# Routed experts in passes of 128 rows, with several experts side by side in TensorE's column groups

## The diff under test

The expert stage works on 48 passes of 128 rows instead of 64 experts of 96 rows. Four experts share three passes. The stationary operand of a matmul is 32 or 64 columns of xgT (or hT), the moving operand the weights of that part's expert, and the output the same rows of the PSUM bank. The loop is unrolled. The ring has six slots for gate and up, five for down. Routing loads five experts ahead; the sixth's gate and up are loaded at the start of the expert stage, as the shared expert's gate and up lie in that slot until then. The rows of down are dealt out so that a partition reads one piece of 8 KB. Both halves of the embedding gate are loaded within the expert stage, and the finish stage keeps 18 gathered rows in place of 12. The rounds for experts with more than 96 tokens keep the old form in a function of their own.

```diff
-EXPERT_RING = 4
+EXPERT_RING = 6
+DOWN_RING = 5
+LATE_RING = 4
...
-    sh_gu, sh_dn = sb("sh_gu", [P, 8, 512]), sb("sh_dn", [P, 2, 1024])
+    sh_gu = keep["w_gu"][:, EXPERT_RING - 1].rearrange("p a k n -> p (a k n)").rearrange("p (k n) -> p k n", k=8)
+    sh_dn = sb("sh_dn", [P, 2, 1024])
...
-        for j in range(EXPERT_RING):
+        for j in range(DOWN_RING):
...
-            (keep["w_dn"][:, j, :, :], W["exp_w_down"][layer].rearrange("e (k p) n -> e p k n", p=P)[e])]
+            (keep["w_dn"][:, j if d is None else d, :, :], W["exp_w_down"][layer].rearrange("e (p k) n -> e p k n", p=P)[e])]
...
+PASSES = 48
+
+
+def pass_parts(p):
+
+    first, e = p % 3, 4 * (p // 3)
+    if first == 0:
+        return [(e, 0, 32), (e, 32, 32), (e, 64, 32), (e + 1, 96, 32)]
+    if first == 1:
+        return [(e + 1, 0, 64), (e + 2, 64, 64)]
+    return [(e + 2, 0, 32), (e + 3, 32, 32), (e + 3, 64, 32), (e + 3, 96, 32)]
...
+        for dst, src in expert_weights(W, layer, keep, R - 1, R - 1, 0)[0:2]:
+            sp.dma_start(dst, src).then_inc(gu_in[R - 1], 16)
+        for p in range(PASSES):
+            done = [e for e in range(n_exp) if last_pass(e) == p]
+            if done:
+                sp.wait_ge(gu_full, p + 1)
+            for e in done:
+                if e + R < n_exp:
+                    for dst, src in expert_weights(W, layer, keep, e + R, e % R, 0)[0:2]:
+                        sp.dma_start(dst, src).then_inc(gu_in[e % R], 16)
+                elif e + R < n_exp + 2:
+                    half = e + R - n_exp
+                    sp.dma_start(keep["ple_gate"][half], ple_gate[:, :, 512 * half:512 * half + 512]).then_inc(ple_in, 16)
+            sp.wait_ge(y_full[1], p + 1)
+            for e in done:
+                if e + D < n_exp:
+                    dst, src = expert_weights(W, layer, keep, e + D, 0, e % D)[2]
+                    sp.dma_start(dst, src).then_inc(dn_in[e % D], 16)
+            for n in range(2):
+                sp.wait_ge(y_copied[n], p + 1)
+            sp.dma_start(y_rows[p * P:(p + 1) * P], y[:, p % 2, :]).then_inc(y_stored[p % 2], 16)
...
+        def gate_up(p):
+            b = p % 2
+            for e in sorted({part[0] for part in pass_parts(p)}):
+                if (e + 1) // R:
+                    pe.wait_ge(gu_in[e % R], 32 * ((e + 1) // R))
+            if p >= 2:
+                pe.wait_ge(h_ready, p - 1)
+            for k in range(8):
+                if k % 4 == 0:
+                    pe.wait_ge(x_copied[k // 4], p + 1)
+                for e, c, n in pass_parts(p):
+                    ins = pe.matmul(bg[b][c:c + n, :].rearrange("p (a n) -> p a n", a=2), xgT[:, b, k, c:c + n], w_gu[:, e % R, :, k, :],
+                                    start=k == 0, stop=k == 7)
+            ins.then_inc(gu_full, 1)
...
+            for n in range(2):
+                if p:
+                    pe.wait_ge(y_copied[n], p)
+                for k in range(2):
+                    for e, c, m in pass_parts(p):
+                        ins = pe.matmul(by[n][c:c + m, :], hT[:, k, c:c + m], w_dn[:, e % D, k, 512 * n:512 * n + 512], start=k == 0, stop=k == 1)
+                ins.then_inc(y_full[n], 1)
...
-    NB = 12
+    NB = 18
...
-        load(ple_gate[1][:, :, :], W["ple_gate_w"][layer].rearrange("(p k) n -> p k n", p=P)[:, :, 512:1024], ple_gate_in)
```

More of the change, by code:

```diff
@@ L1802, in build_more_rounds @@
             with nc.If(most > r * SLOTS):
-                phase(nc, build_experts, T, layer, W, keep, r)
+                phase(nc, build_late_round, T, layer, W, keep, r)
                 phase(nc, build_combination, T, keep)
@@ L1812, in build_more_rounds, with expert_weights, build_late_round @@
     nc.all_engine_barrier()
-def expert_weights(W, layer, keep, e, j):
+def expert_weights(W, layer, keep, e, j, d=None):
     return [(keep["w_gu"][:, j, 0, :, :], W["exp_w_gate"][layer].rearrange("e (p k) n -> e p k n", p=P)[e]),
             (keep["w_gu"][:, j, 1, :, :], W["exp_w_up"][layer].rearrange("e (p k) n -> e p k n", p=P)[e]),
-            (keep["w_dn"][:, j, :, :], W["exp_w_down"][layer].rearrange("e (k p) n -> e p k n", p=P)[e])]
-def build_experts(nc, ctx, T, layer, W, keep, r, sem):
+            (keep["w_dn"][:, j if d is None else d, :, :], W["exp_w_down"][layer].rearrange("e (p k) n -> e p k n", p=P)[e])]
+def build_late_round(nc, ctx, T, layer, W, keep, r, sem):
     n_exp = W["exp_w_gate"].shape[1]
-    R = EXPERT_RING
-    first_round = isinstance(r, int)
-    prefix = "expert_" if first_round else "more_expert_"
+    R = LATE_RING
+    prefix = "more_expert_"
     ident = keep["ident"]
@@ L1888, in body @@
             more = left == R
[L1889 to L1897, removed]
+            sp.wait_ge(gu_full, e + 1)
+            load_gu(e + R if more else j, j)
+            sp.wait_ge(y_full[1], e + 1)
+            load_dn(e + R if more else j, j)
             for n in range(2):
@@ L1904, in _ @@
             sp.wait_ge(y_stored[n], 16 * (n_exp // 2 + 1))
[L1905 to L1910, removed]
+        for j in range(R):
+            sp.wait_ge(gu_in[j], 32 * (n_exp // R + 1))
+            sp.wait_ge(dn_in[j], 16 * (n_exp // R + 1))
     @block.gpsimd
@@ L1963, in body @@
             for k in range(2):
[L1964 removed]
+                src = h[:, b, :].rearrange("p (m k) -> p k m", k=2)[:, k, :]
+                ins = pe.transpose(bh[:, k * SLOTS:(k + 1) * SLOTS], src, ident[0:SLOTS, 0:SLOTS])
             ins.then_inc(h_full, 1)
@@ L2041, in _, with last_pass, build_experts, sb @@
         expert_loop(dve, body)
+PASSES = 48
[6 more added lines that the diff above has]
+    return [(e + 2, 0, 32), (e + 3, 32, 32), (e + 3, 64, 32), (e + 3, 96, 32)]
+def last_pass(e):
+    return 3 * (e // 4) + (0, 1, 2, 2)[e % 4]
+def build_experts(nc, ctx, T, layer, W, keep, sem):
+    n_exp = W["exp_w_gate"].shape[1]
+    R, D = EXPERT_RING, DOWN_RING
+    ident = keep["ident"]
+    def sb(name, shape, dt=F32):
+        return ctx.enter_context(nc.sbuf_tensor("expert_" + name, shape, dt))
+    w_gu, w_dn = keep["w_gu"], keep["w_dn"]
+    lists, token_col = sb("lists", [P, 3, n_exp], I32), sb("token_col", [P, PASSES], I32)
+    xg, xgT = sb("xg", [P, 2, 1024]), sb("xgT", [P, 2, 8, P])
+    silu, h, hT = sb("silu", [P, 2, 256]), sb("h", [P, 2, 256]), sb("hT", [P, 2, P])
+    y = sb("y", [P, 2, 1024])
+    bx = [ctx.enter_context(nc.psum_tensor(f"expert_x_bank{n}", [P, 512], F32)) for n in range(2)]
+    bg = [ctx.enter_context(nc.psum_tensor(f"expert_gu_bank{n}", [P, 512], F32)) for n in range(2)]
+    bh = ctx.enter_context(nc.psum_tensor("expert_h_bank", [P, 2 * P], F32))
+    by = [ctx.enter_context(nc.psum_tensor(f"expert_y_bank{n}", [P, 512], F32)) for n in range(2)]
+    lists_in, cols_ready, ple_in = sem("token_lists_in"), sem("token_cols_ready"), sem("ple_gate_in")
+    gu_in, dn_in = [sem(f"gate_up_in{n}") for n in range(R)], [sem(f"down_in{n}") for n in range(D)]
+    x_in = [sem(f"x_in{n}") for n in range(2)]
+    x_full, x_copied = [sem(f"xT_full{n}") for n in range(2)], [sem(f"xT_copied{n}") for n in range(2)]
+    gu_full, silu_done, h_ready, h_full, h_copied = (
+        sem(n) for n in ("gate_up_full", "silu_done", "h_ready", "hT_full", "hT_copied"))
+    y_full, y_copied = [sem(f"y_full{n}") for n in range(2)], [sem(f"y_copied{n}") for n in range(2)]
+    y_stored = [sem(f"y_stored{n}") for n in range(2)]
+    block = ctx.enter_context(nc.Block())
+    @block.sync
+    def _(sp):
+        table = T["token_table"].rearrange("(r s e) o -> r s (e o)", s=SLOTS, e=n_exp)[0]
+        for first, parts in enumerate((((0, 96, 0), (96, 32, 0)), ((0, 64, 32), (64, 64, 0)), ((0, 32, 64), (32, 96, 0)))):
+            for row, n, slot in parts:
+                sp.dma_start(lists[row:row + n, first, :], table[slot:slot + n]).then_inc(lists_in, 16)
+        y_rows = T["y_dram"].rearrange("e s d -> (e s) d")
+        ple_gate = W["ple_gate_w"][layer].rearrange("(p k) n -> p k n", p=P)
+        for dst, src in expert_weights(W, layer, keep, R - 1, R - 1, 0)[0:2]:
[20 more added lines that the diff above has]
+        for n in range(2):
+            sp.wait_ge(y_stored[n], 16 * PASSES // 2)
+        sp.wait_ge(ple_in, 32)
+    @block.gpsimd
+    def _(pool):
+        def gather(p):
+            if p >= 2:
+                pool.wait_ge(x_full[1], p - 1)
+            pool.indirect_dma_start(xg[:, p % 2, :], None, T["x1_dram"],
+                                    bass.IndirectOffsetOnAxis(token_col[:, p:p + 1], 0)).then_inc(x_in[p % 2], 16)
+        for p in range(PASSES):
+            if p < 3:
+                pool.wait_ge(cols_ready, (2, 4, 7)[p])
+            gather(p)
+    @block.tensor
+    def _(pe):
+        def flip_x(p):
+            b = p % 2
+            pe.wait_ge(x_in[b], 16 * (p // 2 + 1))
+            for n in range(2):
+                if p:
+                    pe.wait_ge(x_copied[n], p)
+                for k in range(4):
```

(112 more changed lines are left out.)

5 lines of the change are left out of this document (2 added, 3 removed).

## The computation

```python
x = layer_norm(DN_ALPHA * x + mix)                       # four mixers, projections
scores = sigmoid(x @ router_w)
_, top_idx = lax.top_k(scores + router_bias, TOP_K)      # 8 of 64 experts for each token
top_w = top_s / top_s.sum(-1, keepdims=True) * 2.5
def expert_block(toks, wts, e):
    xs = x[toks]
    h = silu(xs @ w_gate[e]) * (xs @ w_up[e])            # 1024 -> 256
    return (h @ w_down[e]) * wts[:, None]                # 256 -> 1024
routed = segment_sum(expert_block over all experts)
shared = (silu(x @ sh_gate) * (x @ sh_up)) @ sh_down
ple = sigmoid(x @ ple_gate_w) * (p @ ple_w)
x = layer_norm(DN_ALPHA * x + routed + shared + ple)
```

## Baseline

| what | value |
|---|---|
| time, median of 3 | 3421.66 us (3421.49 to 3432.38) |
| the profiled execution, its own time | 3416.14 us |
| its span | 3414.6 us |
| TensorE (PE) busy | 3236.8 us, 95% |
| VectorE, ScalarE, GpSimd busy | 891.6, 609.6, 523.5 us |
| DMA | 677.83 MB, mean 199 GB/s |
| granted TensorE clock, mean | 0.976 |

### One profiled run, no edit

The page is one execution under the profiler, slowest core; times in us unless marked ns, Lnnn a source line. Parts: engine busy times, 40 slices in busy tenths (PEclk is TensorE's granted clock), DMA queues, the critical chain, the costliest instruction groups (busy, mean ns, idle before and its releaser), DMA issues. The chain is left out here.

```text
span 3414.6 us, 31747 instructions
## 1 busy us (share of the span) xinstructions
PE 3236.8 (95%) x10920; PEld 1576.8 (46%) x10920; DVE 891.6 (26%) x1638; ACT 609.6 (18%) x1328; POOL 523.5 (15%) x794
## 2 busy tenths in 40 slices
PE   8999998997899999998889999989979999999988
PEld 3555454464344444443345554544644444444433
DVE  2112663124111111111721125641241111111117
ACT  2122331101111111111121223300011111111111
POOL 1000282003110101011210002810031010101012
PEclk9999999999999999999999999999989999999999
DMA  6211423216799999997462114232067999999974
GB/s 142 74 50 62 84 62 68 86 37 216 241 349 344 350 345 351 344 346 248 181 117 74 50 62 84 62 68 91 33 217 267 339 343 348 357 337 351 343 255 164
DMA packets 245140, 677.83 MB, mean 199 GB/s; under 512 B 45920, under 2 KB 126464, under 8 KB 211968
## 3 DMA queue, kind: packets, MB, share of 16 engines
q1 hardware_dynamic: 216352, 583.63, 50.7%
q0 software_dynamic: 28672, 92.73, 10.2%
HBM read 614.46 MB, written 62.13 MB: 198 GB/s over the span
## 5 line engine op out<-in xcount | busy, mean ns | idle before, releaser
L1955 PE MATMUL expert_gu_bank<-expert_w_gu,expert_xgT 128*96 128x512 f32 x2048 | 903.2, 594 | 0.2
L1135 PE MATMUL act_bank<-xT,wring 128*128 128x512 f32 (+1 forms) x1728 | 764.2, 596 | 2.8 <-ACT work L726 1.4
L1955 PEld LDWEIGHTS expert_gu_bank<-expert_w_gu,expert_xgT 128*96 128x96 f32 x2048 | 324.4, 163 | 480.2 <-issue 480.2
L1135 PEld LDWEIGHTS act_bank<-xT,wring 128*128 128x128 f32 (+1 forms) x1728 | 319.9, 188 | 406.2 <-issue 402.2
L1975 PE MATMUL expert_y_bank<-expert_w_dn,expert_hT 128*96 128x512 f32 x1024 | 460.8, 592 | 0.8 <-ACT expert_hT L2003 0.8
L2026 DVE TENSOR_TENSOR expert_h<-expert_silu,expert_gu_bank 96x256 f32<-96x256 f32 x128 | 53.5, 418 | 864.9 <-ACT expert_silu L1995 864.9
L1975 PEld LDWEIGHTS expert_y_bank<-expert_w_dn,expert_hT 128*96 128x96 f32 x1024 | 160.6, 167 | 206.8 <-issue 205.6
L1915 POOL COPY expert_token_col<-expert_tokens 96x1 int32 (+1 forms) x128 | 23.0, 179 | 1172.5 <-PE expert_x_bank L1944 1146.1
L1995 ACT ACTIVATE expert_silu<-expert_gu_bank 96x256 f32<-96x256 f32 x128 | 48.9, 382 | 843.5 <-PE expert_gu_bank L1955 843.5
L2039 DVE COPY expert_y<-expert_y_bank 96x512 f32<-96x512 f32 x128 | 87.9, 687 | 375.0 <-PE expert_y_bank L1975 375.0
L1944 PEld LDWEIGHTS expert_x_bank<-ident,expert_xg 96*128 96x128 f32 x1024 | 134.2, 202 | 99.7 <-issue 64.0
(11 more groups left out here) (335 smaller groups left out, 2954.1 us busy)
## 6 DMA issues: line engine op xcount, KB each, us to landing
expert_w_gu<-in_exp_w_gate_dram SPq DMA_DIRECT2D x128, 1024.0 KB, 10.2
expert_w_gu<-in_exp_w_up_dram SPq DMA_DIRECT2D x128, 1024.0 KB, 15.4
expert_w_dn<-in_exp_w_down_dram SPq DMA_DIRECT2D x128, 1024.0 KB, 9.0
wring<-in_w_in_dram SPq DMA_DIRECT2D x50, 1024.0 KB, 5.4
y_scratch<-expert_y SPq DMA_DIRECT2D x128, 384.0 KB, 8.9
wring<-in_w_branch_dram SPq DMA_DIRECT2D x12, 1024.0 KB, 5.0
wring<-in_w_out_dram SPq DMA_DIRECT2D x8, 1024.0 KB, 5.1
wring<-in_w_in_dram SPq DMA_DIRECT2D x18, 256.0 KB, 10.8
```

The source lines that it names most:

```text
L1135: ins = mm(out, lhs, rhs, start=n == 0, stop=n == len(pairs) - 1)
L1955: ins = pe.matmul(bg[b][:, :].rearrange("p (a n) -> p a n", a=2), xgT[:, b, k, :], w_gu[:, j, :, k, :], start=k == 0, stop=k == 7)
```

## Timing with the edit

Change in run time: -8.0%.

The kernel takes 3151.43 us (median of 4, 3146.22 to 3155.26) against 3421.8 us before: a ratio of 0.9205, 95% interval 0.9189 to 0.9222. The profiled execution spans 3144.7 us against 3414.6, so 269.9 us are to be found.

The account below looks back on a forecast made before the run. DMA engines were taken to bound the expert stage at 14.0 us a pass: 672 - 25 + 10, written as 655 us a layer, saving 140 in all. Sum: 3421.66 - 140 - 18 - some 10 = 3250 us, range 3110 to 3370.

Parts of the forecast that it names:

- TensorE sets the pace before the change, and column groups run at once: Expert stage: TensorE paces at 11.3 us an expert; matmuls in different column groups overlap, 30 against 116 ns a record.
- The feared way to slower: Expert stage: same-group record pairs block the in-order queue, pass 18.6 us, kernel about 3760 us; chance of slower 0.08.
- TensorE's own pass, 11.7 us forecast: Expert stage: a pass keeps an expert's 11.3 us plus some 0.3 for longer flips, 562 us a layer.
- The DMA term, 14.0 us a pass: Expert stage: weight loads, slowed by gathers, need 12.2 us at 428 GB/s, 15 at 350; 14.0 taken, 672 us a layer.
- More slots fill the gaps: Expert stage loads: the backlog that two more slots allow should fill gaps, within the 14.0 us taken for a pass.
- Five experts loaded ahead, -25 us, and a tail of +10: Expert stage, each layer: some 25 us less as five experts are already loaded at its beginning, plus 10 us of tail.
- TensorE will show waits for weights: Expert stage after the change: TensorE would show waits for weights; no size given.
- Finish and start: Finish: early embedding gate load removes an 18.3 us wait, some 10 us smoother finish; expert stage's start a few us longer.

## Afterwards

### Why the prediction was right in direction and short in size

**The main cause.** The kernel is faster since TensorE goes through 48 passes of 12.1 us a layer in place of 64 of 11.3 us: 581 against 725 us. With the packing alone undone, and all else as changed, the kernel took 3421.62 us, 0.9989 of the kernel before (0.9973 to 1.0005). The packing is needed for the gain but does not make all of it: with four slots and down pieces of 4 KB, as before the change, the packed kernel took 3268.07 us, 157 us under the kernel before measured beside it. The rest, some 115 us, came with the weights being asked for earlier, by two more slots or by an earlier issue.

**TensorE sets the pace before the change, and column groups run at once: right.** Before the change TensorE was busy throughout the stage, an expert every 11.33 us. For the groups the forecast took a mixer matmul of 32 columns at 30 ns a record, beside 116 ns at full width at the same length of record, as evidence. It carried over from 128 moving columns to 512: four parts of 32 cost 111 ns a record where one of 96 cost 441. The feared way to slower, pairs of records that block the queue for a pass of 18.6 us, did not come; four-part passes take as long as two-part ones, 12.1 us. The Trainium skill, "TensorE: Matmul & The Clock Gate", section "Measured speedup vs the span model", gives a measured speedup of 2.38 for three column tiles of 32. The trace agrees that such matmuls overlap, and shows 4 x 111 = 444 ns for four beside 441 ns for one of 96 columns.

**TensorE's own pass, 11.7 us forecast: too low, 12.1 measured.** The forecast took the 11.3 us of an expert of 96 rows and added 0.3 us for longer flips (which makes 11.6). With one matmul of full width a step a pass of 128 rows took 11.42 us, 0.05 more than the 11.37 of 96 rows with the packing undone. The rest, 0.69 us, came with the column groups: each of the four sections of a pass grew by 0.13 to 0.21 us, which speaks for a price of each change between full-width flips and groups. The forecast left it out.

**The DMA term, 14.0 us a pass: the step that failed.** The forecast let the DMA engines set the pass. It read a stretch of 221 GB/s at a DMA share near 1 as gathers slowing the weight loads, took the average of 350 GB/s for what a loaded stage gets, and put 14.0 us on a pass, some 375 GB/s. But 350 GB/s was what TensorE asked for: 3.93 MB an expert in 11.33 us is 347. The changed kernel asks for more and got 421 GB/s from 1000 to 1440 us, with a gather in each pass, so the DMA floor is 5.24 MB / 421 GB/s = 12.45 us a pass, and TensorE's 12.11 us could hold until the 42nd pass on what was loaded ahead. The low stretches did not show a limit: they stand as well in the kernel with the packing undone (164 GB/s beside 434), whose TensorE never waited for weights, and with four slots in place of six they come where the queue is nearly empty (248 GB/s, share 0.74). The gathers were not it, since they run in every pass at 421 GB/s. The pieces were not it: with down put back to 4 KB alone the kernel took 3149.85 us. The share misled: 350 GB/s showed 1.01 and 421 showed 1.02, so a share near 1 did not mean that nothing more could be moved. What slows the engines in a short queue while their share stays near 1, no run took apart. This term was worth more than the whole miss of about 100 us: 70 us a layer were forecast for the stage, 138.8 and 138.0 were measured, 137 us too little in all, and 35 us went the other way in finish and start. With 12.45 us a pass in place of 14.0 the forecast's own sum gives 48 x 12.45 - 25 + 10 = 583 us for the stage, beside 586.2 and 587.0 measured. (With 14.0 it gives 657, where 655 was written.)

The Trainium skill, "DMA: Bandwidth & Descriptors", section "Where 436 GB/s comes from", puts the ports' ceiling at 435 GB/s, names some 358 as what binds a transfer from device memory, and calls a measured 425 near the ports' rate. The trace bears out the first and the last: 421 GB/s from 1000 to 1440 us, nine tenths of it (4.72 of 5.24 MB a pass) read from device memory, with one core in use. At 358 a pass would have taken an estimated 14.6 us.

**More slots fill the gaps: right in effect, wrong in mechanism.** With four slots the changed kernel took 3270.87 us. But with four slots and the gate and up loads issued 6 us earlier it took 3152.17. What two more slots bought was lead: with four, in the pass looked at, the up weights of its second expert were asked for 11 us before they were needed and landed after 13.7. The earlier issue bought nearly the same without the room for more slots: its expert stages were 9 us longer than with six slots, and their starts 6 to 7 us shorter.

**Five experts loaded ahead, -25 us, and a tail of +10.** No run took the head start away alone. It fed the stock that TensorE drew on while 421 GB/s came in and 433 were asked for. The tail, from the last hidden activation to the finish stage, went from 13.7 to 20.2 us in the second layer, with stores that land 18 us after their issue.

**TensorE will show waits for weights: hardly.** From 900 to 1450 us it shows 0.5 us ahead of gate and up. Two of the last passes had their activations late, 13.15 and 13.78 us after the one before, largely since ScalarE stood at a result buffer whose store had not landed. But the forecast's picture is close behind: with TensorE at 11.42 us a pass (one matmul of full width a step) waits of 0.3 to 2.2 us came from the 19th pass on, and the kernel took 3141.74 us in one run, only 10 less.

**Finish and start.** Forecast for both layers: 28 us won in the finish, and a few lost at the start, which were left out of the sum. Measured: 11.0 us won in the second layer's finish and 6.8 between the first layer's experts and the second layer's router; 9.6 and 12.5 us lost at the starts, and 2.8 ahead of the first router. With the packing undone the same places won 15.9 and lost 17.1 us. They nearly cancel, and that is why the rest of the change moved nothing by itself. So two misses of opposite sign meet in the kernel's time: the expert stages won 137 us more than forecast, these places 35 us less. That the total came nearer to the forecast than the stage did is luck.

### What to carry to other kernels

When a matmul leaves columns of TensorE unused, other weights can stand beside it in groups of 32 or 64 columns, and a step costs the same; count a price for each change between full width and groups (0.13 to 0.21 us here). A low rate at a high DMA share does not show a limit: work out first what the kernel asks for (here 3.93 MB in 11.33 us, 347 GB/s), and look at the rate where a backlog is sure. Where a refill is late, look first at what the issuing engine waits for ahead of it; moved ahead of one wait it gave here the time that two more slots gave (3152.17 and 3151.43 us, where four slots with the old order took 3270.87).

### What the runs showed of the hardware

- The DMA engines kept 421 GB/s from 1000 to 1440 us on mixed traffic: weights in pieces of 8 KB, gathers and stores of 4 KB rows. With the down weights in pieces of 4 KB it was 419.
- The DMA share was 1.01 at 350 GB/s (before) and 1.02 at 421 (changed); with the packing undone it was 0.96 at 345.
- With four slots a wait of 3.04 us on TensorE was followed by 4 us at a granted clock of 0.56 to 0.59 (mostly the lower level of 1.2 GHz), and gate and up took 8.77 us in place of 7.07: 1.7 us lost on top of the wait. In the three kernels looked at for this (four slots, four slots with the earlier issue, and one full-width matmul a step; first layer, 900 to 1500 us), every wait of 2.7 us or more was followed by gate and up of 8.5 to 9.9 us, and none of 1.2 us or less; of the waits of 1.9 to 2.3 us some were (8.8) and some were not (7.1).
